# Two transformer blocks in one kernel: high-part products first and norm products ahead of low parts at the entries of stages

## The chip, the cores and the metric

One Trainium2 chip, one core. The metric is the time of one execution on the device in microseconds; runs are given by their median. Names of engines: PE is TensorE (PEld its weight loads), DVE is VectorE, ACT is ScalarE, SP is the engine that issues the weight transfers.

## The reference

Two blocks follow each other on a sequence of 256 tokens of width 1024 (the first block has 16 meta tokens more, 272 in all). The first has two layers (a recurrent and a latent attention mixer with a squared-ReLU MLP, then a pooling mixer with an MLP), the second has two layers as below. All is float32.

```python
def rms_norm(x, g):
    xf = x.astype(jnp.float32)
    y = xf * lax.rsqrt(jnp.mean(xf * xf, axis=-1, keepdims=True) + EPS)
    return (y * g.astype(jnp.float32)).astype(x.dtype)

def conv_ffn(h, w_up, w_conv, w_down):
    gate, up = jnp.split(causal_dwconv(h @ w_up, w_conv), 2, axis=-1)
    return (jax.nn.silu(gate) * up) @ w_down

def per_layer_embed(x, p_i, g_pre, w_gate, w_proj, g_post):
    gate = jax.nn.sigmoid(rms_norm(x, g_pre) @ w_gate)
    return rms_norm(gate * (p_i @ w_proj), g_post)

def second_block(...):
    for i in range(DEPTH):
        h = rms_norm(x, g_pre_mix[i])
        if i < N_A_LAYERS:
            mix = short_conv_mixer(h, w_sc_in[i], w_sc_conv[i], w_sc_out[i])
        else:
            j = i - N_A_LAYERS
            if j == 0:
                k, v = shared_kv(x, g_kv, w_kv)
            mix = diff_attention(h, k, v, ...)
        x = x + rms_norm(mix, g_post_mix[i])
        ffn = conv_ffn(rms_norm(x, g_pre_ffn[i]), w_ffn_up[i], w_ffn_conv[i], w_ffn_down[i])
        x = x + rms_norm(ffn, g_post_ffn[i])
        x = x + per_layer_embed(x, p[i], g_pre_ple[i], w_ple_gate[i], w_ple_proj[i], g_post_ple[i])
    return x
```

## The kernel before

Everything stays on chip; X (128 partitions, 8 feature tiles j, tokens) is the residual. The weights stream through in units of 128x1024 elements: SP loads a unit into one of four buffers RAW, ScalarE copies it into the high part WH (line 356), VectorE makes the low part WL as the difference (line 363). A unit is loaded when the low part of four units earlier is done, and a WH buffer is reused when its products of seven units earlier are done.

Activations are split in the same way into a high part UH (ScalarE, `split_hi`, line 548) and a low part UL (VectorE, `split_lo`, line 552). A product of two float32 matrices is three passes on TensorE for each of the eight feature tiles k: high weight by high part, high weight by low part, low weight by high part. Ordinary output tiles are made by `products` (line 380), one tile of 24 passes after the other.

The first four output tiles of a stage are made together by `first_products` (line 425): for each k, the four tiles take their three passes, so that the work can begin when only the first UL are there. One such entry is 8 x 4 x 3 = 96 passes. There are eight: mlp0 at 182 us (272 tokens), mlp1 at 393, sc at 569, ffn0 at 665, gate0 at 853, kv at 886, ffn1 at 1008 and gate1 at 1196 us.

Five of them (ffn0, gate0, kv, ffn1, gate1) follow the norm of the stage before. There TensorE makes the sum of squares by tokens (`root_sum`, `root_begin`, `root_end`, line 474), ScalarE its root (518), VectorE the reciprocal (525), TensorE spreads it over the partitions (`root_spread`, line 532), and `enter_vector` and `enter_scalar` form the new X, its high and low parts and its squares. `add_normed` multiplies the output M of the stage before by the spread norm (line 1928) and adds it to X (line 1931): for the first two tiles singly (128x256), then for pairs (128x512). `square` (447) and `add_squares` (458, 461) prepare the next sum of squares. In the kv entry a second set of parts, XH and XL, with another gain, follows for the queries.

Each engine runs its list in the order in which it is written, and waits on counters: kinds "uh" and "ul" tell of the parts of a tile, "x2" of a new X, "rsp" of the spread norm, "mr" of a multiply. In the entries of the gate stages and of kv, `keep_going` (414) puts filler products into TensorE's list ahead of the entry. Ahead of ffn0 and ffn1 stand products of the layer's embedding (PH, PL) instead. Some tiles have one extra short product ahead (378).

Of the kernel before, what the change touches and what calls it, by code (L numbers as in the profile page):

```python
# [8 lines left out]
T = 272  # L9
NM = 16  # L10
S = 256
# [267 lines left out]
def program(nc, xin, pin, gains, cst, wpack, out):  # L279
# [13 lines left out]
    with ctx:  # L293
# [38 lines left out]
        def g(name, j=0, p=128):  # L332
            return G[0:p, GAT[name] + j:GAT[name] + j + 1]
# [4 lines left out]
        def X_(j, a=NM, b=T):  # L338
            return X[:, j, a:b]
# [26 lines left out]
        def part(n, hi, k, a, b):  # L366
            w = len(units[n][4])
            return (WH if hi else WL)[n % NH][:, k * w + a:k * w + b]
# [48 lines left out]
        def first_products(t, bs, xh, xl, ready, w):  # L417

            for _, n in bs:
                t.wait_ge("wl", n)  # L420
            for k in range(8):
                t.wait_ge(*ready(k))
                for x, (b, n) in enumerate(bs):
                    for p, (hw, x_) in enumerate(((1, xh), (1, xl), (0, xh))):
                        ins = t.e.matmul(PS[:, b, 0:w], part(n, hw, k, 0, 128), x_(k),  # L425
                                         start=k == 0 and p == 0, stop=k == 7 and p == 2)
            return ins


# [21 lines left out]
        def add_squares(v, st, i, p, w):  # L451

            if p == 0:
                return
            v.wait_ge("sq", st, p)
            v.wait_ge(*(("acc", st, p - 1) if p > 1 else ("sq", st, 0)))
            acc = ACC[i][:, :, 0:w]
            v.e.tensor_tensor(acc, acc, SQ[p % 2][:, :, 0:w], ALU.add).then_inc(*v.mark("acc", st, p))
            if p == 3:
                v.wait_ge("acc", st, 3)  # L460
                v.e.tensor_tensor(acc[:, 0, :], acc[:, 0, :], acc[:, 1, :], ALU.add).then_inc(*v.mark("acc", st, 4))
# [88 lines left out]
        def split_lo(v, key, lo, src, gc, hi):  # L550
            v.wait_ge("uh", *key)
            v.e.scalar_tensor_tensor(out=lo, in0=src, scalar=gc, in1=hi.bitcast(f32), op0=ALU.mult,  # L552
                                     op1=ALU.subtract).then_inc(*v.mark("ul", *key))
# [1366 lines left out]
                    split_hi(a, (st, j), UHS[:, j, 0:S], X_(j), g(gain, j))  # L1920
                square(a, st, 0, p, X[:, 2 * p:2 * p + 2, NM:T], S)

        def add_normed(v, st, prev, j, n):

            ms, xs = XM[prev][:, j:j + n, :], X[:, j:j + n, NM:T]
            v.wait_ge("rsp", prev)
            v.wait_ge("m", prev, j + n - 1)
            v.e.tensor_tensor(ms, ms, spread(prev, S).unsqueeze(1).to_broadcast([128, n, S]), ALU.mult).then_inc(
                *v.mark("mr", st, j))
            v.wait_ge("mr", st, j)  # L1930
            v.e.tensor_tensor(xs, xs, ms, ALU.add).then_inc(*v.mark("x2", st, j))
            for i in range(1, n):
                sig.also(("x2", st, j + i), ("x2", st, j))

        def enter_vector(v, st, prev, gain, split=0, ahead=0):
            root_recip(v, prev, S)
            dve_split(v, split)
            for p in range(4):
                if p == 0:
                    add_normed(v, st, prev, 0, 1)  # L1940
                    add_normed(v, st, prev, 1, 1)
                else:
                    add_normed(v, st, prev, 2 * p, 2)
                for j in (2 * p, 2 * p + 1):
                    split_lo(v, (st, j), ULS[:, j, 0:S], X_(j), g(gain, j), UHS[:, j, 0:S])
            dve_split(v, ahead)
            for p in range(4):
                add_squares(v, st, 0, p, S)

        XM = {"sco": M, "do": M, "f0": M, "f1": M, "ple0": MM2, "ple1": MM2}  # L1950
# [1057 lines left out]
```

## Time and profile before

| | us |
|---|---|
| median of 3 runs | 1237.69 |
| lowest, highest | 1235.57, 1239.85 |
| the profiled execution | 1234.66 |
| its span | 1232.8 |
| TensorE busy | 1204.1 |
| VectorE busy | 886.6 |
| ScalarE busy | 734.2 |

The span is the time from the first to the last instruction; 1.9 us of the execution lie around it. Busy times count what an engine works on; a matmul's end is modelled, so that successive matmuls overlap in the rows, and the distance of their starts tells more than their durations. An idle time in a row is the time in which the engine did nothing ahead of that instruction, with the engine that it waited for.

### The profile page before, as it was taken

To read this page: it belongs to the slowest core of one execution; us is meant where nothing else is said; L and a number is where in the kernel's file an instruction comes from. 1 tells how busy PE (TensorE), PEld (TensorE's weight loads), DVE (VectorE), ACT (ScalarE), POOL (GpSimd) and SP (SyncE) were. 2 spreads that over 40 slices of the span, in tenths; PEclk is the share of its full clock that TensorE was granted. 3 is DMA by queue.
4 is the path that set the end of the run, shared out by engine and by line. 5 is a ranking of instruction groups with operands and counts; after the bars stand their busy time and mean duration, and the time that the engine had idled before them with its cause. 6 is when DMAs were issued, how large, how long until landed. Compare 5 with 4: busy or idle time off the path is not lost.

```text
span 1232.8 us, 24212 instructions
## 1 busy us (share of the span) xinstructions
PE 1204.1 (98%) x10122; PEld 1178.7 (96%) x10122; DVE 886.6 (72%) x1464; ACT 734.2 (60%) x1258; POOL 18.6 (2%) x36
## 2 busy tenths in 40 slices
PE   8999999999999999999999999999999999999997
PEld 8999799999999999999999999999889899999996
DVE  6886566765447776454876899956787868999556
ACT  6873456664445766334555666655766866666555
POOL 1120000000000000000000000000000000000000
PEclk9999999999999999999999999999899999999999
DMA  7233154655552666554763666474374236665741
GB/s 273 85 121 100 52 170 146 200 184 183 170 165 87 218 207 190 197 195 130 221 197 122 197 213 211 162 230 136 122 234 160 91 120 186 214 210 170 223 141 35
DMA packets 59753, 205.51 MB, mean 167 GB/s; under 512 B 6739, under 2 KB 9340, under 8 KB 59516
## 3 DMA queue, kind: packets, MB, share of 16 engines
q1 hardware_dynamic: 57536, 201.21, 50.1%
q10 hardware_dynamic: 2108, 2.75, 0.6%
q8 instruction: 80, 1.31, 0.4%
q14 instruction: 29, 0.24, 0.1%
HBM read 202.87 MB, written 1.06 MB: 165 GB/s over the span
## 4 chain that ended last, share of the span: by engine, by line
PE 83%; DVE 8%; ACT 6%; issue 1%; DMA 1%; ACTq 0%; DVEq 0%
PE PS L380 66%; PE PS L425 7%; DVE WL L363 2%; PE PS L392 2%; ACT WH L356 2%; PE PS L2493 1%; PE PS L474 1%; DMA RAW<-wpack 1%; PE PS L532 1%; ACT L544 1%; DMA X<-xin 1%; ACT EE L2651 1%; PE PS L709 0%; PE PS L2560 0%; DVE UL L552 0%
## 5 line engine op out<-in xcount | busy, mean ns | idle before, releaser
L363 DVE TENSOR_TENSOR WL<-RAW,WH 128x1024 fp32r<-128x1024 f32 (+2 forms) x387 | 458.3, 1197 | 207.5 <-ACT WH L356 207.1
L356 ACT ACTIVATE WH<-RAW 128x1024 fp32r<-128x1024 f32 (+2 forms) x387 | 392.4, 1034 | 205.4 <-PE PS L380 178.3
L380 PE MATMUL PS<-UH,WH 128*128 128x256 f32 (+1 forms) x1464 | 411.8, 281 | 6.4 <-DVE WL L363 3.3
L380 PE MATMUL PS<-UH,WL 128*128 128x256 f32 (+1 forms) x1464 | 408.4, 279 | 0.0
L380 PE MATMUL PS<-UL,WH 128*128 128x256 f32 (+1 forms) x1464 | 408.2, 279 | 0.0
L380 PEld LDWEIGHTS PS<-UH,WH 128*128 128x128 f32 x1464 | 274.8, 188 | 7.9 <-issue 3.5
L380 PEld LDWEIGHTS PS<-UL,WH 128*128 128x128 f32 x1464 | 274.9, 188 | 0.0
L380 PEld LDWEIGHTS PS<-UH,WL 128*128 128x128 f32 x1464 | 274.7, 188 | 0.0
L380 PE MATMUL PS<-HH,WL 128*128 128x272 f32 (+1 forms) x512 | 144.5, 282 | 0.0
L380 PE MATMUL PS<-HH,WH 128*128 128x272 f32 (+1 forms) x512 | 144.5, 282 | 0.0
L380 PE MATMUL PS<-HL,WH 128*128 128x272 f32 (+1 forms) x512 | 144.2, 282 | 0.0
L380 PE MATMUL PS<-FH,WH 128*128 128x256 f32 x352 | 97.3, 277 | 0.0
L380 PE MATMUL PS<-FH,WL 128*128 128x256 f32 x352 | 97.2, 276 | 0.0
L380 PE MATMUL PS<-FL,WH 128*128 128x256 f32 x352 | 97.2, 276 | 0.0
L380 PEld LDWEIGHTS PS<-HL,WH 128*128 128x128 f32 x512 | 96.3, 188 | 0.0
L380 PEld LDWEIGHTS PS<-HH,WH 128*128 128x128 f32 x512 | 96.2, 188 | 0.0
L380 PEld LDWEIGHTS PS<-HH,WL 128*128 128x128 f32 x512 | 96.2, 188 | 0.0
L425 PE MATMUL PS<-UH,WH 128*128 128x256 f32 (+1 forms) x240 | 68.9, 287 | 1.8 <-DVE UL L552 1.5
L425 PE MATMUL PS<-UL,WH 128*128 128x256 f32 (+1 forms) x240 | 67.8, 282 | 0.0
L425 PE MATMUL PS<-UH,WL 128*128 128x256 f32 (+1 forms) x240 | 67.7, 282 | 0.0
L380 PEld LDWEIGHTS PS<-FL,WH 128*128 128x128 f32 x352 | 66.1, 188 | 0.0
L380 PEld LDWEIGHTS PS<-FH,WH 128*128 128x128 f32 x352 | 66.1, 188 | 0.0
(421 smaller groups left out, 2053.7 us busy)
## 6 DMA issues: line engine op xcount, KB each, us to landing
RAW<-wpack SPq DMA_DIRECT2D x361, 512.0 KB, 4.2
RAW<-wpack SPq DMA_DIRECT2D x18, 384.0 KB, 3.6
RAW<-wpack SPq DMA_DIRECT2D x6, 256.0 KB, 2.6
C<-cst SPq DMA_DIRECT2D x1, 1072.0 KB, 5.7
HB<-bias_rows ACTq DMA_DIRECT2D x1, 1024.0 KB, 5.3
out<-X SPq DMA_DIRECT2D x4, 256.0 KB, 2.4
X<-xin SPq DMA_DIRECT2D x2, 272.0 KB, 5.7
X<-xin ACTq DMA_DIRECT2D x2, 272.0 KB, 5.8
```

Source lines behind the costliest of these rows:

```text
L356: a.e.activation(WH[n % NH][:, 0:w], RAW[n % NR][:, 0:w], ACT.Copy).then_inc(*a.mark("wh", n))
L363: v.e.tensor_tensor(WL[n % NH][:, 0:w], RAW[n % NR][:, 0:w], WH[n % NH][:, 0:w].bitcast(f32), ALU.subtract).then_inc(*v.mark("wl", n))
L380: ins = t.e.matmul(o, part(n, hw, kw, a, b), x(kx), start=first and not i and not p, stop=last and i == len(kcs) - 1 and p == 2)
L392: ins = t.e.matmul(o, x(kx), part(n, hw, kw, 0, w), start=not i and not p, stop=i == len(kcs) - 1 and p == 2)
L425: ins = t.e.matmul(PS[:, b, 0:w], part(n, hw, k, 0, 128), x_(k), start=k == 0 and p == 0, stop=k == 7 and p == 2)
L474: return t.e.matmul(o, src[:, m, a:z], ONE[:, 0:1], start=start, stop=stop)
L532: ins = t.e.matmul(PS[:, b, a:z], rooted(st, x).to_broadcast([128, 128]), ID[:, 0:z - a], start=True, stop=True)
L544: a.e.activation(SM[:, 60:61], EPS[:, 0:1], func)
L2493: ins = t.e.matmul(PS[:, b, 0:256], x[:, k, 128 * i:128 * i + 128], part(n, hw, kw, 0, 256), start=k == 0 and p == 0, stop=k == 7 and p == 2)
L2651: ins = a.e.activation(e, e, ACT.Exp, bias=s[:, 2 * i + m:2 * i + m + 1], scale=-1.0, accum_out=s[:, 4 + 2 * i + m:5 + 2 * i + m])
```

## The change

In `first_products` each k now waits for the high part alone ("uh") and makes, for each of the four tiles, the pass of the high weight and that of the low weight with the high part; then it waits for the low part ("ul") and makes the four passes with it. In the entries after a norm VectorE's list is written in another order: `add_normed` is cut into `mul_normed` and `add_normed`; from the second pair on, the multiply of the next pair stands ahead of the low part of the even tile of the last pair, and the add between that low part and the one of the odd tile. The first sum of squares (`add_squares` of pair 1) stands ahead of the last two low parts.

```diff
             for k in range(8):
+                t.wait_ge("uh", *ready(k)[1:])
+                for b, n in bs:
+                    t.e.matmul(PS[:, b, 0:w], part(n, 1, k, 0, 128), xh(k), start=k == 0, stop=False)
+                    t.e.matmul(PS[:, b, 0:w], part(n, 0, k, 0, 128), xh(k), start=False, stop=False)
                 t.wait_ge(*ready(k))
-                for x, (b, n) in enumerate(bs):
-                    for p, (hw, x_) in enumerate(((1, xh), (1, xl), (0, xh))):
-                        ins = t.e.matmul(PS[:, b, 0:w], part(n, hw, k, 0, 128), x_(k),
-                                         start=k == 0 and p == 0, stop=k == 7 and p == 2)
+                for b, n in bs:
+                    ins = t.e.matmul(PS[:, b, 0:w], part(n, 1, k, 0, 128), xl(k), start=False, stop=k == 7)
             return ins
...
-            for p in range(4):
-                if p == 0:
-                    add_normed(v, st, prev, 0, 1)
-                    add_normed(v, st, prev, 1, 1)
-                else:
-                    add_normed(v, st, prev, 2 * p, 2)
-                for j in (2 * p, 2 * p + 1):
-                    split_lo(v, (st, j), ULS[:, j, 0:S], X_(j), g(gain, j), UHS[:, j, 0:S])
+
+            def low(j):
+                split_lo(v, (st, j), ULS[:, j, 0:S], X_(j), g(gain, j), UHS[:, j, 0:S])
+
+            for j in range(2):
+                mul_normed(v, st, prev, j, 1)
+                add_normed(v, st, prev, j, 1)
+            for p in range(1, 4):
+                mul_normed(v, st, prev, 2 * p, 2)
+                low(2 * p - 2)
+                add_normed(v, st, prev, 2 * p, 2)
+                low(2 * p - 1)
+            add_squares(v, st, 0, 1, S)
+            low(6)
+            low(7)
             dve_split(v, ahead)
-            for p in range(4):
+            for p in (2, 3):
                 add_squares(v, st, 0, p, S)
```

On VectorE at the entry of ffn0 there stands before, from the add of tile 1 on (M is multiplied by the norm, X is the sum, UL the low part, WL a weight unit, ACC the sum of squares):

```order
L1931 TENSOR_TENSOR X<-X,M 128x256
L552 SCALAR_TENSOR_TENSOR UL<-X,G,UH 128x256 x2
L1928 TENSOR_TENSOR M<-M,PS 128x512
L1931 TENSOR_TENSOR X<-X,M 128x2x256
L552 SCALAR_TENSOR_TENSOR UL<-X,G,UH 128x256 x2
L1928 TENSOR_TENSOR M<-M,PS 128x512
L1931 TENSOR_TENSOR X<-X,M 128x2x256
L552 SCALAR_TENSOR_TENSOR UL<-X,G,UH 128x256 x2
```

Both low parts of a pair stand together, behind its add and ahead of the next multiply. In the changed kernel the same place reads:

```order
L1937 TENSOR_TENSOR X<-X,M 128x256
L1930 TENSOR_TENSOR M<-M,PS 128x512
L554 SCALAR_TENSOR_TENSOR UL<-X,G,UH 128x256
L1937 TENSOR_TENSOR X<-X,M 128x2x256
L554 SCALAR_TENSOR_TENSOR UL<-X,G,UH 128x256
L1930 TENSOR_TENSOR M<-M,PS 128x512
L554 SCALAR_TENSOR_TENSOR UL<-X,G,UH 128x256
L1937 TENSOR_TENSOR X<-X,M 128x2x256
L554 SCALAR_TENSOR_TENSOR UL<-X,G,UH 128x256
```

A multiply and an add of the following pair now stand between and ahead of the low parts. On TensorE the first k of the same entry (WH3 to WH6 and WL3 to WL6 are the four weight units) is before:

```order
L425 MATMUL PS<-UH,WH3 128x256
L425 MATMUL PS<-UL,WH3 128x256
L425 MATMUL PS<-UH,WL3 128x256
L425 MATMUL PS<-UH,WH4 128x256
L425 MATMUL PS<-UL,WH4 128x256
L425 MATMUL PS<-UH,WL4 128x256
```

The second pass already needs the low part. After the change the four passes with UL stand last in a k:

```order
L424 MATMUL PS<-UH,WH3 128x256
L425 MATMUL PS<-UH,WL3 128x256
L424 MATMUL PS<-UH,WH4 128x256
L425 MATMUL PS<-UH,WL4 128x256
L424 MATMUL PS<-UH,WH5 128x256
L425 MATMUL PS<-UH,WL5 128x256
L424 MATMUL PS<-UH,WH6 128x256
L425 MATMUL PS<-UH,WL6 128x256
L428 MATMUL PS<-UL,WH3 128x256
L428 MATMUL PS<-UL,WH4 128x256
L428 MATMUL PS<-UL,WH5 128x256
L428 MATMUL PS<-UL,WH6 128x256
```

The number of passes is the same, 96 in an entry; the low part of a k is first needed eight passes later.

## Rows read from the trace of the kernel before

**Rows 1.** The page: busy time by engine, and the chain that ended last.
```profile
PE 1204.1 (98%) x10122; PEld 1178.7 (96%) x10122; DVE 886.6 (72%) x1464; ACT 734.2 (60%) x1258; POOL 18.6 (2%) x36
...
PE 83%; DVE 8%; ACT 6%; issue 1%; DMA 1%; ACTq 0%; DVEq 0%
```

**Rows 2.** Line 425: idle time ahead of it until whom, us, times.
```profile
  DVE UL L552: 1.9, 5
```

**Rows 3.** The chain in order of time, entries ffn0 and ffn1: start, us, what.
```profile
664.75 11.66 PE PS L425 x96
...
1007.81 11.67 PE PS L425 x96
```

**Rows 4.** Timeline of DVE, ffn0: start, us, what, [idle before, releaser].
```profile
664.12 0.48 DVE L552 SCALAR_TENSOR_TENSOR UL<-X,G,UH 128x256 fp32r<-128x256 f32 x1
664.78 0.48 DVE L552 SCALAR_TENSOR_TENSOR UL<-X,G,UH 128x256 fp32r<-128x256 f32 x1 [0.18 <-ACT UH L548]
665.18 0.68 DVE L1928 TENSOR_TENSOR M<-M,PS 128x512 f32<-128x512 f32 x1
665.90 0.69 DVE L1931 TENSOR_TENSOR X<-X,M 128x512 f32<-128x512 f32 x1
667.16 0.89 DVE L552 SCALAR_TENSOR_TENSOR UL<-X,G,UH 128x256 fp32r<-128x256 f32 x2 [0.58 <-ACT UH L548]
```

**Rows 5.** Timeline of ACT, ffn0.
```profile
663.45 0.51 ACT L548 ACTIVATE UH<-X,G 128x256 fp32r<-128x256 f32 x1 [1.10 <-DVE X L1931]
...
666.62 0.91 ACT L548 ACTIVATE UH<-X,G 128x256 fp32r<-128x256 f32 x2 [0.81 <-DVE X L1931]
```

**Rows 6.** Timeline of PE, ffn0: the product ahead, the entry's first, the next tile's.
```profile
664.34 0.28 PE L380 MATMUL PS<-PH,WL 128*128 128x256 f32 x1
664.75 0.36 PE L425 MATMUL PS<-UH,WH 128*128 128x256 f32 x1
...
676.25 0.28 PE L380 MATMUL PS<-UH,WH 128*128 128x256 f32 x1
```

**Rows 7.** Timelines of PE, ACT and DVE, gate0: fillers, first product, root sum, parts.
```profile
851.57 0.40 PE L414 MATMUL PS<-ONE 128*128 128x256 f32 x2
852.59 0.36 PE L425 MATMUL PS<-UH,WH 128*128 128x256 f32 x1 [0.62 <-DVE UL L552]
...
864.26 0.58 PE L474 MATMUL PS<-ONE,ACC 128*128 128x1 f32 x4
...
851.29 0.51 ACT L548 ACTIVATE UH<-X,G 128x256 fp32r<-128x256 f32 x1 [1.92 <-DVE X L1931]
...
863.69 0.42 DVE L461 TENSOR_TENSOR ACC<-ACC 128x256 f32<-128x256 f32 x1
```

**Rows 8.** kv: timelines of PE and DVE; last, one stretch with PE's granted clock.
```profile
898.63 0.50 PE L474 MATMUL PS<-ONE,ACC 128*128 128x1 f32 x4
899.38 0.39 PE L380 MATMUL PS<-UH,WH 128*128 128x256 f32 x1 [0.24 <-DVE WL L363]
...
904.11 0.71 PE L532 MATMUL PS<-ID,RS 128*128 128x128 f32 x4 [1.72 <-DVE RS L525]
...
885.23 0.48 DVE L552 SCALAR_TENSOR_TENSOR UL<-X,G,UH 128x256 fp32r<-128x256 f32 x1
...
897.32 0.87 DVE L552 SCALAR_TENSOR_TENSOR XL<-X,G,XH 128x256 fp32r<-128x256 f32 x2
...
903.90 0.16 DVE L525 RECIPROCAL RS<-RS 128x2 f32<-128x2 f32 x1
...
882.00:888.70 6.70, 6.32 (x23) 4.82 (x24) 5.48 (x12) 5.39 (x14) 0.00 (x0) 0.50 0.49 162
```

**Rows 9.** Timeline of PE, sc: the entry's first product.
```profile
568.71 0.36 PE L425 MATMUL PS<-UH,WH 128*128 128x256 f32 x1 [0.24 <-DVE UL L552]
```

**Rows 10.** The chain in order of time: long runs in mlp1 and sc's output.
```profile
407.98 157.79 PE PS L380 x1392
...
639.82 19.81 PE PS L380 x168
```

More of the change, by code:

```diff
@@ L1921, in enter_scalar, with mul_normed @@
                 square(a, st, 0, p, X[:, 2 * p:2 * p + 2, NM:T], S)
-        def add_normed(v, st, prev, j, n):
-            ms, xs = XM[prev][:, j:j + n, :], X[:, j:j + n, NM:T]
+        def mul_normed(v, st, prev, j, n):
+            ms = XM[prev][:, j:j + n, :]
             v.wait_ge("rsp", prev)
@@ L1929, in add_normed @@
                 *v.mark("mr", st, j))
+        def add_normed(v, st, prev, j, n):
+            ms, xs = XM[prev][:, j:j + n, :], X[:, j:j + n, NM:T]
             v.wait_ge("mr", st, j)
```

## The prediction

> **What bounds the kernel now.** I read the page's summary and its chain of work first. TensorE is busy for 98% of the span, and 83% of the chain that ended last lies on it [rows 1]. So only what holds TensorE up counts, and the next view is who holds it up at the line that is changed. The products of the eight stage entries, line 425, lost 1.9 us in five places while a low part was waited for [rows 2]; the reader is to see that this list knows only idle time, not what a late start does behind it. The chain in order of time then shows the entries as whole pieces of 96 products [rows 3].
>
> The five entries that follow a normed sum (before the two ffn stages, the two gate stages and the keys) run a loop on three engines. VectorE multiplies the pair by the norm and adds it to X, ScalarE makes the two high parts, VectorE makes the two low parts, and only then the next pair begins. A pair takes 667.16 - 664.78 = 2.4 us the first time and 2.79 us afterwards, and 0.58 us of it is VectorE waiting for ScalarE [rows 4]. ScalarE in its turn waits 0.81 us for the next X [rows 5]. TensorE needs 24 products for a pair, 24 x 0.118 = 2.83 us. The two rates are nearly equal, so TensorE stalls at the start and loses a little at each pair: at ffn0 the first product of the entry starts 0.41 us after the last embedding product, where 0.12 us is normal [rows 6].
>
> **The change, part 1: VectorE's order.** Nothing is added or removed: the same five multiplies, five adds, eight low parts and three sums of squares. In a pair the cover for the 0.58 us is now the next multiply. By start-to-start spacings (multiply to the add that needs it 0.72 us, low part to its neighbour 0.41 us [rows 4]; for a 512-wide operation followed by one that does not need it I take 0.61 us, its 0.68 us less the 0.07 us by which a 0.48 us low part overlaps its successor) a pair becomes 0.61 + 0.41 + 0.61 + 0.41 = 2.04 us. The first low part pays: it stood at 664.12, and now a multiply goes there, so it moves to 664.73 and lands at 665.21. The add of pair 1 moves from 665.90 to 665.14, low part 1 from 664.78 to 665.75. The waits that this adds: a low part waits for its high part with the next add queued behind it. The high part of k = 2 would end at about 666.4 and its low part stands at 666.75, so the queue is not held. Before pair 3 at ffn0 and ffn1 ScalarE has a weight split of 1.04 us that used to sit in its idle time; it now delays the last high parts by some 0.4 us, which TensorE needs 2 us later. I cost it at nothing.
>
> **Part 2: TensorE's order.** For each k eight products need only the high part and four the low part. At ffn0 the high part of k = 0 is made at 663.45 + 0.51 = 663.96 [rows 5], TensorE is free at 664.34 + 0.12 = 664.46 [rows 6], so it starts without a stall; eight products later, at 665.40, it wants the low part, which is there from 665.21 plus 0.15 us (the same distance as from 664.12 + 0.48 to 664.75). It just fits, and every later low part comes 2.04 us a pair against a need of 2.83 us.
>
> - **ffn0, ffn1.** Before: from 664.34 to the first product behind the entry at 676.25, 11.91 us [rows 6]. After: 97 spacings without a stall. TensorE has two spacings for products of this shape: 157.79 us / 1392 = 0.1134 us and 19.81 us / 168 = 0.1179 us [rows 10]; which one a stretch has changes at disturbances. 97 of them are 11.0 or 11.4 us. I take the slower, since the embedding products just ahead run at it: gain 0.48 us, twice (ffn1 shows the same 11.67 us piece [rows 3]). The faster end is 0.9 us each.
> - **gate0, gate1.** Here two filler products end early, at 851.57 + 0.24 = 851.81, and TensorE waits until 852.59 [rows 7]. The high part ends at 851.29 + 0.51 = 851.80, so the start comes at 851.95. The low part of k = 0 is made 0.61 us later than before and is usable at 853.20, eight products end at 852.97: a new stall of 0.23 us. Then 88 products at 0.118: the root sum stands at 863.6 instead of 864.26. Gain 0.64 us, twice; at the faster spacing 1.0 us. VectorE's last sum of squares, which ended at 864.11 [rows 7] and held that root sum by 0.2 us, ends some 2.8 us earlier.
> - **kv.** TensorE loses nothing inside this entry, but VectorE does: from 885.23 to its first XL at 897.32 are 12.09 us [rows 8]. The same work by the spacings above, six wide ones of 0.61, eight low parts of 0.40 and 2.4 us of sums, is 9.3 us, so VectorE is 2.8 us earlier at the reciprocal of 903.90, on which TensorE waited 1.72 us at 904.11 [rows 8]. ScalarE's splits that feed the XL run ahead of it by the same loop. What is late next is TensorE itself: its root sum stands at 898.63, the following 24 products no longer wait for a weight split (they started at 899.38) and would start at 899.0, and 24 x 0.118 later it is 901.9. So the line of 904.11 moves to 901.9: gain 2.2 us, the largest term.
> - **sc.** Its X is summed elsewhere; only TensorE's order changes. The product at 568.71 had 0.24 us of idle ahead [rows 9], or 0.24 + 0.28 - 0.11 = 0.40 us against a normal spacing. The high part of k = 0 is there by 567.7. Gain 0.40 us.
> - **mlp0, mlp1.** mlp0 has a late first product by 0.1 us, mlp1 none: 0.1 us in all.
>
> Sum: 2 x 0.48 + 2 x 0.64 + 2.2 + 0.4 + 0.1 = 4.9 us. Does it reach the end? Behind ffn0 the chain of waits runs from TensorE's norm products through ScalarE's copy, its table load and a weight split back to TensorE, so it starts from the point that moves. Behind gate0 it passes a weight transfer, whose buffer is released by VectorE after the same root. I take all of it as passed on.
>
> **The rivals.** (a) *The gain is swallowed behind the entries.* The gate stages and the attention are chains over ScalarE, VectorE and transfers; if one of their waits has a root that does not move, gate0 and most of kv are lost and 0.96 + 0.64 + 0.5 = 2.1 us remain: 1235.6 us. Against it: each chain that I followed starts at a root sum or spread of TensorE.
>
> (b) *The half clock in front of kv.* From 882.0 to 888.7 TensorE had half its clock, 1.2 instead of 2.4 GHz, a mean of 0.50 [rows 8], after a quiet stretch behind the gate stage. Products there are 0.213 us apart. After the change this quiet stretch comes about 1.7 us earlier in the run. If the clock comes back when it did, 8 more products of kv are slow: 8 x 0.095 = 0.8 us, and since TensorE is now what is late at 901.9, all of it counts; if it comes back still later, some 16 products and 1.5 us. Then the gain is 4.1 to 3.4 us and the time 1233.6 to 1234.3 us. In the other direction at most 0.6 us more is won, since VectorE's reciprocal bounds it at 901.3. The Trainium skill, "TensorE: Matmul & The Clock Gate", section "What's actually happening", says that the activity watch runs freely and does not start anew with a kernel, so that the place of a clock change is not tied to the work; by that rule this rival is open in both directions. One profile cannot show it.
>
> (c) *The slower spacing settles in a long run; the change ends slower.* mlp1 has 1392 products at 0.1134 us behind its entry and no wait in that run [rows 10]. If the new order of the entry leaves TensorE in the other spacing there, it costs 1392 x 0.0045 = 6.2 us, more than the sum: 1237.69 - 4.9 + 6.2 = 1239.0 us; with the shorter runs of sc and mlp0 up to 1242. It decides as soon as the spacing behind 408 us reads 0.118. Against it: mlp1 has no stall today and gets none, and the spacing changes there at the norm products, which stay.
>
> (d) *The change doesn't do what it says:* if low parts still come last because ScalarE paces the pairs, kv keeps its 904.11 and only the starts are won, about 2.3 us: 1235.4 us. ScalarE's own work for a pair is 0.91 us of high parts plus 0.61 us of squares and 0.64 us or less of fills, 2.2 us against 2.04, so it paces at worst by 0.1 us a pair.
>
> **How the numbers follow.** The profiled execution took 1234.66 us with a span of 1232.8 us; the median of the runs is 1237.69 us, 3.0 us above it. 4.9 us off the median give 1232.8 us. I give the forecast (around 4.9 us, over the bound) 0.55, (b) 0.20, half of it on each side of the bound, (a) and (d) together 0.18, (c) 0.07. The bound is 0.3%, 3.7 us, about what a measurement of this kernel can tell from no change. Faster by over 0.3%: 0.55 + 0.10 = 0.65. Within: 0.10 + 0.18 + 0.03 of (c) = 0.31. Slower: the other 0.04 of (c), where sc and mlp0 join in. The range goes from all entries at the faster spacing (2 x 0.43 + 2 x 0.36 more, and 0.6 at kv, 2.2 us in all: 1230.6) to (a) at 1235.6, and 1.5 us further at both ends, since the runs before lie 2.1 us to either side of their median: 1229.1 to 1237.1 us.
>
> **What would show it.** Right: line 425 and its successors without idle time at sc, ffn0 and ffn1, pieces of about 11.4 us; a pair of low parts every 2.0 to 2.2 us on VectorE; the norm products of kv about 15.8 us behind the start of its entry instead of 18.0; the idle time ahead of them gone. Wrong: idle time of TensorE for a high or low part at k of 2 or more, a root spread of kv that still waits for VectorE, a spacing of 0.118 us in mlp1, or the same 2 us of idle found again later in the attention.

## The result and the profile after

The changed kernel takes 1228.53 us, median of 6 executions (1227.26 to 1231.22); the kernel before, run beside it, 1235.84 us (6 executions, 1234.83 to 1239.85). The ratio is 0.994, 95% interval 0.9927 to 0.9954: 7.3 us faster, where 4.9 us were forecast. The profiled execution took 1228.74 us with a span of 1226.9 us, 5.9 us less than the one before. So the direction was right, and so was the place of most of the gain; the time came out below the range of 1229.1 to 1237.1 us.

The page of the kernel after, busy time and chain [rows 1]:

```profile
PE 1203.0 (98%) x10122; PEld 1179.0 (96%) x10122; DVE 883.4 (72%) x1464; ACT 734.2 (60%) x1258; POOL 18.6 (2%) x36
...
PE 85%; ACT 6%; DVE 6%; DMA 1%; issue 1%; ACTq 0%; DVEq 0%
```

TensorE's work is the same to 1.1 us, but 85% of the chain that ended last lies on it instead of 83%, and VectorE's share of that chain went from 8% to 6%. Line 425 of before is now three lines: 424 and 425 (high part with the high and the low weight), and 428 (low part). The idle time ahead of line 428, by whom was waited for [rows 2]:

```profile
  DVE UL L554: 0.4, 2
```

1.9 us in five places became 0.4 us in two; these two are the gates. TensorE at the entry of ffn0, at the first low part of gate0, and at kv (root sum, norm products), in the first profile of after [rows 6 to 8]:

```profile
662.31 0.28 PE L380 MATMUL PS<-PH,WL 128*128 128x256 f32 x1
662.42 0.28 PE L424 MATMUL PS<-UH,WH 128*128 128x256 f32 x1
...
673.38 0.28 PE L380 MATMUL PS<-UH,WH 128*128 128x256 f32 x1
...
851.20 0.28 PE L425 MATMUL PS<-UH,WL 128*128 128x256 f32 x1
851.46 0.74 PE L428 MATMUL PS<-UL,WH 128*128 128x256 f32 x4
...
895.83 0.50 PE L476 MATMUL PS<-ONE,ACC 128*128 128x1 f32 x4
...
899.10 0.61 PE L534 MATMUL PS<-ID,RS 128*128 128x128 f32 x4
```

At ffn0 the first product follows the last embedding product after 0.11 us instead of 0.41 us, and the entry takes 10.96 us instead of 11.50 us. At gate0 the first low part comes 0.26 us behind the product ahead of it, where 0.12 us is normal, and the second 0.22 us behind the first (851.68 us; the row above merges the four). At kv the norm products stand without a wait, 3.27 us behind the root sum instead of 5.48 us. VectorE at ffn0 (every second low part) and at kv [rows 4, 8]:

```profile
662.75 0.48 DVE L554 SCALAR_TENSOR_TENSOR UL<-X,G,UH 128x256 fp32r<-128x256 f32 x1
...
664.74 0.48 DVE L554 SCALAR_TENSOR_TENSOR UL<-X,G,UH 128x256 fp32r<-128x256 f32 x1
...
883.55 0.48 DVE L554 SCALAR_TENSOR_TENSOR UL<-X,G,UH 128x256 fp32r<-128x256 f32 x1
...
892.19 0.88 DVE L554 SCALAR_TENSOR_TENSOR XL<-X,G,XH 128x256 fp32r<-128x256 f32 x2
...
898.76 0.16 DVE L527 RECIPROCAL RS<-RS 128x2 f32<-128x2 f32 x1
```

A pair takes 1.99 us (forecast 2.04), and from the first UL of kv to its first XL are 8.64 us instead of 12.09 us (forecast 9.3).

**A ledger.** All kernels that hold the same 10122 products can be laid beside each other: the start of TensorE's n-th product in one profile, less its start in the first profile of before, is its lead. The table gives how much the lead grew from one place to the next, in us (plus is a gain; the columns are profiles of experiments told below; E9 is the kernel before again, E5 and E10 are the kernel after again). An example from the rows: the norm products of kv start at 904.11 us before and 899.10 us after, a lead of 5.01 us.

```
from (us of before), place     forecast  after    E5    E10 |    E9 |    E1     E2     E3
  0  up to mlp0                    0     +0.17  -0.47  -0.40 | -0.72 | +0.50  +0.46  -0.14
182  mlp0 entry                  0.1     +0.19  +0.19  +0.19 | +0.01 | +0.19  -0.55  +0.19
393  mlp1 entry                    0     +0.41  +0.41  +0.41 | +0.41 | +0.41  +0.41  +0.41
568  sc entry                    0.40    +0.49  +0.49  +0.49 | -0.41 | +0.49  -0.41  +0.49
580  sc, its output                0     +0.77  +0.01  +0.79 | +0.77 | +0.79  +0.78  +0.77
664  ffn0 entry                  0.48    +0.84  +0.48  +0.46 | -0.06 | +0.46  -0.53  +0.60
676  ffn0 behind it                0     -1.26  -1.18  -0.02 | -0.01 | -0.40  +0.01  -0.53
852  gate0 entry, root sum       0.64    +0.78  +1.13  +1.16 | -0.02 | -0.01  -0.25  -0.03
866  gate0's rest, kv            2.2     +2.73  +3.52  +2.68 | +0.25 | -1.14  +0.91  +2.65
905  attention, do                 0     -0.09  -1.82  -0.94 | -1.44 | -0.08  -0.53  -0.38
1007 ffn1 entry                  0.48    +0.83  +0.48  +0.47 | -0.09 | +0.43  -0.12  +0.44
1019 ffn1 behind it                0     +0.06  -0.05   0.00 | -1.30 | -0.45  +0.05  -0.45
1195 gate1 entry, root sum       0.64    +0.78  +1.20  +0.78 |  0.00 |  0.00  +0.19   0.00
1207 gate1's rest (to 1222)        0     -0.31  -0.02   0.00 | -0.31 | -0.01  -0.31  -0.29
     lead at 1222                4.9      6.39   4.36   6.06 | -2.93 |  1.18   0.11   3.73
```

The rows join end to end, so that nothing is left out between them; in mlp0 and mlp1 the lead moves by 0.01 us at most behind the entry. In the first profile of after the span shows 0.5 us less than the lead at 1222 us. 0.36 us of it go in the last products, which now run at half clock. Windows near the end, of after and then of before (the third number from the end is TensorE's mean granted clock, 1.00 for 2.4 GHz and 0.50 for half of it):

```profile
1218.00:1220.00 2.00, 0.71 (x4) 0.41 (x2) 1.22 (x2) 1.62 (x5) 0.00 (x0) 0.50 0.00 0
```
```profile
1224.00:1226.00 2.00, 0.59 (x4) 0.40 (x4) 1.33 (x3) 2.00 (x6) 0.00 (x0) 1.00 0.00 0
```

### The profile page after: what moved, and what is told of

It reads as the page before. It is cut to its first block, busy times and chain, and to the rows that moved or that the text cites. A ratio compares the mean times of both kernels' runs of the same rounds, so it can differ in the third digit from the quotient of the medians.

```text
span 1226.9 us, 24212 instructions
## 1 busy us (share of the span) xinstructions
PE 1203.0 (98%) x10122; PEld 1179.0 (96%) x10122; DVE 883.4 (72%) x1464; ACT 734.2 (60%) x1258; POOL 18.6 (2%) x36
## 4 chain that ended last, share of the span: by engine, by line
PE 85%; ACT 6%; DVE 6%; DMA 1%; issue 1%; ACTq 0%; DVEq 0%
PE PS L380 68%; PE PS L424 2%; PE PS L428 2%; PE PS L425 2%; PE PS L392 2%; DVE WL L363 2%; ACT WH L356 1%; DMA RAW<-wpack 1%; PE PS L476 1%; PE PS L2506 1%; PE PS L534 1%; ACT EE L2664 1%; ACT L546 1%; DMA X<-xin 1%; PE PS L711 0%
## 5 line engine op out<-in xcount | busy, mean ns | idle before, releaser
L380 PE MATMUL PS<-UH,WH 128*128 128x256 f32 (+1 forms) x1464 | 412.4, 282 | 5.7 <-DVE WL L363 3.1
L380 PE MATMUL PS<-UH,WL 128*128 128x256 f32 (+1 forms) x1464 | 409.0, 279 | 0.0
L380 PE MATMUL PS<-UL,WH 128*128 128x256 f32 (+1 forms) x1464 | 408.8, 279 | 0.0
L380 PEld LDWEIGHTS PS<-FH,WL 128*128 128x128 f32 x352 | 66.1, 188 | 0.0
L424 PE MATMUL PS<-UH,WH 128*128 128x256 f32 (+1 forms) x240 | 59.1, 281 | 0.0
L425 PE MATMUL PS<-UH,WL 128*128 128x256 f32 (+1 forms) x240 | 58.8, 280 | 0.0
```

The costliest lines, as they stand in the source:

```text
L380: ins = t.e.matmul(o, part(n, hw, kw, a, b), x(kx), start=first and not i and not p, stop=last and i == len(kcs) - 1 and p == 2)
L424: t.e.matmul(PS[:, b, 0:w], part(n, 1, k, 0, 128), xh(k), start=k == 0, stop=False)
L425: t.e.matmul(PS[:, b, 0:w], part(n, 0, k, 0, 128), xh(k), start=False, stop=False)
```

## Experiments

**Theory A:** the starts of the entries belong to TensorE's order, the gain at kv to VectorE's; the parts add up. Its rival: one of the two orders does everything. **Theory B**, formed from the ledger's lines with no forecast: the two spacings of TensorE's products (0.113 and 0.118 us from start to start, called the faster and the slower rate below) and the half clock ahead of kv fall anew in each execution. Its rival: they belong to the program.

### E1, TensorE's order alone

```diff
-            for j in range(2):
-                mul_normed(v, st, prev, j, 1)
...
+            for p in range(4):
+                if p == 0:
+                    add_normed(v, st, prev, 0, 1)
...
```
(`enter_vector` as before, `first_products` as after.)

> TensorE's new order of products alone; VectorE keeps the order of before. Theory A (the starts of the entries belong to TensorE's order, the 2.8 us at kv to VectorE's): the starts at sc, ffn0, ffn1, gate0 and gate1 are without the wait for a low part, about 0.5 + 2 x 0.5 to 0.95 + 2 x 0.64 to 0.9 us = 2.8 to 4.2 us, with mlp1's entry 0.4 us more; at kv the wait of about 1.7 us for VectorE's reciprocal at the root spread stays or grows by what TensorE is early. In all 2.8 to 4.6 us faster than the kernel before, 1.3 to 4 us slower than the kernel after. Rival (TensorE's order alone does everything): like the kernel after, 5.7 to 7.3 us faster than before, and the wait at the root spread of kv gone.

Measured: 1233.49 us (11 executions) against 1234.69 us of the kernel before, ratio 0.9992, interval 0.9983 to 1.0. The gain is 1.2 us by the medians and at most 1.7 parts in 1000, 2 us, by the interval, where Theory A asked for 2.8 to 4.6 us. TensorE in its profile, at the root sums of gate0 and gate1 and at the norm products of kv:

```profile
861.84 0.58 PE L476 MATMUL PS<-ONE,ACC 128*128 128x1 f32 x4 [0.53 <-DVE ACC L463]
...
1206.15 0.58 PE L476 MATMUL PS<-ONE,ACC 128*128 128x1 f32 x4 [0.66 <-DVE ACC L463]
...
902.82 0.71 PE L534 MATMUL PS<-ID,RS 128*128 128x128 f32 x4 [1.72 <-DVE RS L527]
```

The gate entries do start 0.63 us earlier, but their end now waits for VectorE's last sum of squares; in the ledger both gates stand at 0.00. The wait of 1.72 us at kv [rows 8] stays to the hundredth. So the rival falls, TensorE's order does not do everything; and Theory A is wrong in its sum, since at the gates the order does not keep what it wins. Part of what this one profile lacks is not the order's: 1.14 us went ahead of kv's first product, where TensorE had half its clock for some 10 us instead of 6.8 us (see E5).

### E2, VectorE's order alone

```diff
-                t.wait_ge("uh", *ready(k)[1:])
-                for b, n in bs:
-                    t.e.matmul(PS[:, b, 0:w], part(n, 1, k, 0, 128), xh(k), start=k == 0, stop=False)
...
+                for x, (b, n) in enumerate(bs):
+                    for p, (hw, x_) in enumerate(((1, xh), (1, xl), (0, xh))):
...
```

> VectorE's new order alone; TensorE keeps the order of before (high, low, high for each product). Theory A: at ffn0, ffn1, gate0 and gate1 the first low part comes 0.6 us later, so each of these starts loses about 0.6 us, the later stalls inside the entries go (-0.3 us each); kv gains 2.8 us. In all 0.5 to 2.0 us faster than before. Rival (VectorE's order does nothing, the rest is TensorE's): the time of before or up to 2.4 us slower, with the wait at the root spread of kv unchanged at 1.7 us.

Measured: 1233.88 us (12 executions), ratio 0.9996, interval 0.9985 to 1.0007: no difference. TensorE at the first products of ffn0 and gate0 and at the norm products of kv; last, the idle time ahead of line 425 by releaser:

```profile
664.70 0.36 PE L425 MATMUL PS<-UH,WH 128*128 128x256 f32 x1 [0.78 <-DVE UL L552]
...
853.02 0.36 PE L425 MATMUL PS<-UH,WH 128*128 128x256 f32 x1 [1.24 <-DVE UL L552]
...
903.38 0.61 PE L532 MATMUL PS<-ID,RS 128*128 128x128 f32 x4
...
  DVE UL L552: 4.3, 5
```

The wait at kv's norm products is gone, as Theory A says: they stand 15.45 us behind the entry's first product instead of 17.97 us. But every entry after a norm starts later, 1.24 us of idle time at gate0 instead of 0.62 us [rows 7], since the multiply of the next pair now stands ahead of the first low part and TensorE's second product needs that part: 4.3 us in five places instead of 1.9 us. This profile, too, had half clock for some 10 us ahead of kv, and lost 1.6 us there, so its ledger shows less of the gain at kv than there is; its losses at mlp0 and in sc's entry lie where the edit changes nothing, and belong to the execution. Together, the medians of E1 and E2 win 1.2 + 0.8 = 2.0 us, neither clear of nothing; the change that has both wins about 7 us. The rows show how: TensorE's order alone ends in a wait for VectorE at the root sums of the gates, VectorE's order alone begins with a wait for the low part, and in the change neither wait is left, but for the 0.4 us ahead of the low parts of the gates.

### E3, VectorE's new order at kv only

```diff
+            if st != "kv":
+                for p in range(4):
+                    n = 2 if p else 1
+                    for j in range(2 * p, 2 * p + 2, n):
+                        mul_normed(v, st, prev, j, n)
+                        add_normed(v, st, prev, j, n)
+                    low(2 * p)
+                    low(2 * p + 1)
...
+                return
```

> TensorE's new order everywhere, VectorE's new order in the entry of kv alone; the ffn and gate entries keep VectorE's old order. Theory A: everything that VectorE's order is worth is at kv, so this is as fast as the kernel after, and the gate entries lose the stall of 0.27 us in front of their first low part (it comes 0.6 us earlier): 0.3 to 1.3 us faster than after, the larger number where the products behind that stall also change from 0.118 to 0.113 us. Against it: a pair takes VectorE 2.79 us in the old order and TensorE 24 x 0.1134 = 2.72 us, so at the faster spacing the ffn entries may lose about 0.1 to 0.3 us each. Rival (the new order is needed in all entries): ffn and gate entries lose 0.5 us or more each, 2 us slower than after.

Measured: 1231.09 us (6 executions), ratio 0.9974, interval 0.9963 to 0.9985; the kernel after has 0.994 to 0.9946. That is 3.6 us below the kernel before, about half of what the change wins. So Theory A's form of it (all that VectorE's order is worth is at kv) is wrong. TensorE at the root sum of gate0 and the norm products of kv:

```profile
862.49 0.58 PE L476 MATMUL PS<-ONE,ACC 128*128 128x1 f32 x4 [0.65 <-DVE ACC L463]
...
899.80 0.61 PE L534 MATMUL PS<-ID,RS 128*128 128x128 f32 x4
```

kv has its 2.65 us, and both gates stand at zero again. So 2 x 0.8 to 1.2 us of VectorE's order are at the gates' root sums, by way of the sums of squares. The ffn entries lose at most 0.4 us by it.

### E4, the first low part early

```diff
+            low(0)
             for p in range(1, 4):
                 mul_normed(v, st, prev, 2 * p, 2)
-                low(2 * p - 2)
+                if p > 1:
+                    low(2 * p - 2)
```

> The kernel after with one step of VectorE moved: the first low part stands ahead of the multiply of the second pair, in all entries. Theory A: the stall of 0.27 us in front of the first low product of gate0 and gate1 goes, 0.5 us in all, and if it is what puts the 88 products behind it at 0.118 instead of 0.113 us, another 0.4 us each: 0.5 to 1.3 us faster than after. Rival (that stall comes from ScalarE's high part, or the spacing is not tied to it): no difference from after, the stall or the spacing of 0.118 us stays.

Measured: 1227.52 us (5 executions), ratio 0.994, interval 0.9927 to 0.9953, the same as after. TensorE at gate0:

```profile
850.82 0.28 PE L425 MATMUL PS<-UH,WL 128*128 128x256 f32 x1
850.93 0.64 PE L428 MATMUL PS<-UL,WH 128*128 128x256 f32 x4
```

The gap of 0.26 us is gone (0.11 us from one to the next), as expected, but the products behind it stay at 0.118 us at both gates, so the stall is not what sets the spacing (in E5 the stall was there, and both gates ran at 0.113 us). 0.24 us for each gate, from 11.62 to 11.38 us, is less than the scatter of the executions.

### E5 and E10, the kernel after again; E9, the kernel before again

Nothing is edited in these; each gives a second or third profile.

> The changed kernel once more, beside the others of this series. Theory B (the two spacings of TensorE's products, 0.113 and 0.118 us, are set anew at each disturbance and fall differently from execution to execution): the waits and their places are as in the first profile, but some of the long runs of products have the other spacing, so the span moves by up to 1.3 us for 288 products and 0.4 us for an entry. Rival (the spacing belongs to the program): each run of products has the spacing that it had, within 0.001 us, and the span is the same within 0.3 us. Time 5.7 to 8.5 us below the kernel before in both cases.

> The changed kernel a third time. Theory B: the waits at the entries are those of the two profiles so far (none at sc; 0.18 us or none at ffn0 and ffn1; 0.25 to 0.27 us at the first low part of the gates), while the spacings behind them fall anew; its time lies 6 to 8.5 us below the kernel before. Rival: one of the two profiles so far was the rule, and this one repeats it in every run of products.

> The kernel before once more, with a second profile. Theory B (spacings of 0.113 or 0.118 us and the length of the half clock ahead of the keys fall anew in each execution): its stalls at the entries are those of the first profile (0.41 us at ffn0, 0.9 us at gate0, the wait for VectorE at the root spread of the keys), but some long runs of products, such as the 288 products before 722 us, or the half clock of 6.8 us, come out otherwise, and its time lies up to 3 us above the first profile's 1234.66 us. Rival (the spacings belong to the program): the same spacing in each run of products.

Measured: E5 1229.82 us (6 executions) against 1236.78 us, ratio 0.9946, interval 0.993 to 0.9961; E10 1228.51 us (4) against 1235.63 us, 0.9942, 0.992 to 0.9964; E9 1236.23 us (10), 0.9999, 0.9985 to 1.0013. The gain was measured three times, 7.3, 7.0 and 7.1 us. The waits at the entries stayed as they were, as expected (in E10 0.27 and 0.25 us at the first low part of the gates; in E9 1.73 us at kv's norm products). The chain in order of time, runs of products whose length is count times spacing: sc's output (x168) and ffn0's tiles (x288) in the first profile of after, then mlp1 in it; the same two runs in E5; in E10; then mlp1's entry and the runs of ffn0 and ffn1 in E9 [rows 3, 10]:

```profile
638.58 19.08 PE PS L380 x168
686.93 33.94 PE PS L380 x288
407.21 160.50 PE PS L380 x1416
```
```profile
639.20 19.81 PE PS L380 x168
688.65 33.94 PE PS L380 x288
```
```profile
639.15 19.07 PE PS L380 x168
687.92 32.67 PE PS L380 x288
```
```profile
393.57 11.00 PE PS L425 x96
689.87 32.69 PE PS L380 x288
1034.24 33.94 PE PS L380 x288
```

33.94 / 288 is 0.1178 us, 32.67 / 288 is 0.1134 us, and one program has both, in different executions. The kernel before had 11.41 us at mlp1's entry in its first profile and has 11.00 us in its second, so the 0.41 us of the ledger there belong to the first profile, not to the change. Theory B holds for the spacings, and its rival falls. The half clock, as windows of 870 to 895 us (the third number from the end is TensorE's mean granted clock), of before, after, E5 and E1:

```profile
870.00:895.00 25.00, 23.11 (x168) 21.36 (x168) 19.85 (x40) 17.73 (x35) 0.00 (x0) 0.86 0.36 121
```
```profile
870.00:895.00 25.00, 23.34 (x171) 21.58 (x170) 21.68 (x47) 21.60 (x44) 0.00 (x0) 0.86 0.47 148
```
```profile
870.00:895.00 25.00, 23.02 (x193) 21.78 (x191) 22.27 (x46) 21.65 (x43) 0.00 (x0) 1.00 0.45 147
```
```profile
870.00:895.00 25.00, 23.43 (x160) 21.67 (x159) 18.49 (x40) 16.56 (x34) 0.00 (x0) 0.80 0.32 105
```

E5 has no half clock there at all. It gains 3.52 us instead of 2.73 us in this part of the ledger, and then VectorE is what is late. TensorE of E5, the entry's first product and the norm products of kv:

```profile
883.64 0.36 PE L424 MATMUL PS<-UH,WH 128*128 128x256 f32 x1 [0.45 <-ACT UH L550]
...
899.53 0.71 PE L534 MATMUL PS<-ID,RS 128*128 128x128 f32 x4 [1.36 <-DVE RS L527]
```

E1 has half clock for longer (0.80) and loses 1.14 us, all of it ahead of kv's first product, although no wait there became longer. A third place that falls either way is the first head of the attention. TensorE's transposes there, in the first profile of after and in E10:

```profile
924.74 0.52 PE L2527 MATMUL PS<-ID,EE 128*128 128x128 f32 x3 [0.32 <-DVE EE L2781]
```
```profile
924.93 0.52 PE L2527 MATMUL PS<-ID,EE 128*128 128x128 f32 x3 [1.13 <-DVE EE L2781]
```

The kernel before shows a small and a large wait as well, no idle time in the first profile and 1.13 us in E9; in E5 it was 1.41 us. What decides it stays open.

### E6, the sums of squares last

```diff
-            add_squares(v, st, 0, 1, S)
             low(6)
             low(7)
             dve_split(v, ahead)
-            for p in (2, 3):
+            for p in range(4):
```

> The changed kernel with one part of VectorE's new order undone: the three sums of squares stand behind all low parts again, as before; the multiplies stay ahead of the low parts. Theory C (what frees the root sums of the gates and the keys is the shorter pair, by 2.8 us for an entry): no difference from the kernel after, within 0.5 us, no wait at the root sums. Rival (moving the first sum ahead is what frees them): the root sums of gate0 and gate1 wait again, 0.3 to 0.9 us each, and the time is 0.6 to 1.8 us above the kernel after.

Measured: 1231.61 us (5 executions), ratio 0.9965, interval 0.9951 to 0.9978. VectorE's last sum of gate0 in its profile (in the first profile of after it stood at 859.22 us):

```profile
859.91 0.43 DVE L463 TENSOR_TENSOR ACC<-ACC 128x256 f32<-128x256 f32 x1
```

It ends at 860.34 us, 1.8 us ahead of the root sum at 862.15 us, so no root sum waits and the rival falls in its mechanism: the shorter pairs free the root sums, not the sum that was moved. The median is nevertheless 1.8 us above E5's, as far as the rival asked, with intervals that overlap, while the two profiled executions took 1230.45 us (E6) and 1230.68 us (E5). E6's profile has both ffn runs of 288 products at the slower rate (33.94 us each), which the moved sum does not touch. The 0.5 us of Theory C is missed; whether that is the scatter of five and six executions or belongs to this order stays open.

### E7, E8, E11 and E12: throw-away products

The kernel already has short products of 192 columns ahead of some runs, whose results are thrown away. The question is whether one more of them sets the spacing of the run behind it. E7 is the kernel after with one more in the sixth pair of units of both ffn stages:

```diff
-        SHORT_UP = ({3: 192, 4: 192, 10: 192}, {3: 192, 4: 192, 10: 192})
+        SHORT_UP = ({3: 192, 4: 192, 5: 192, 10: 192}, {3: 192, 4: 192, 5: 192, 10: 192})
```

> The changed kernel with one more throw-away product of 192 columns, at the start of the sixth pair of units of both ffn stages. Theory B (a short product lets the run behind it fall into the spacing of 0.113 us): the products from the sixth pair on to 720 us run at 0.113 us, 1.1 us less than in the first profile of after, if that execution has them at 0.118 us; it costs about 0.13 us in each stage. So between 0.3 us slower and 1 us faster than the kernel after. Rival (the spacing is set by something else, such as which units and buffers are read): these products stay at 0.118 us, 0.3 us slower.

Measured: 1228.12 us (5 executions), ratio 0.9935, interval 0.9922 to 0.9947. The runs ahead of the new product and behind it, in both stages of E7; then the same part of both stages in E8, which lacks it:

```profile
687.93 5.48 PE PS L380 x48
693.49 27.23 PE PS L380 x240
...
1027.98 5.68 PE PS L380 x48
1033.75 27.25 PE PS L380 x240
```
```profile
686.83 33.94 PE PS L380 x288
...
1025.93 33.94 PE PS L380 x288
```

27.23 / 240 is 0.1135 us in both stages, against 0.118 us in both stages of E8. In ffn1 the products ahead of the new one ran at 0.118 us and those behind it at 0.1135 us, so there the run turned at the short product; in ffn0 they ran at 0.113 us already. More than this one turn E7 does not show: in the profiles without the new product, too, 15 of 22 runs of 288 have the faster rate.

E8 is E4 with a short product in the gate entries, ahead of the last bank's first product:

```diff
+                    if short and k == 0 and b == bs[-1][0]:
+                        t.e.matmul(PS[:, b, 0:short], part(n, 1, k, 0, 128), xh(k)[:, 0:short], start=True, stop=True)
```

> The kernel with the first low part early (the stalls of the gates gone), and in the entries of gate0 and gate1 alone one throw-away product of 192 columns ahead of the last bank's first product. Theory B: the entries of the gates, 90 products at 0.118 us in every profile so far in which they begin behind a wait, fall to 0.113 us: 0.4 us less each, less 0.13 us for the product; with the products behind them (70, 0.3 us) up to 0.6 us each. 0.3 to 1.2 us faster than the kernel without it. Rival: spacing unchanged, 0.3 us slower.

Measured: 1228.61 us (6 executions), ratio 0.9941, interval 0.9924 to 0.9958. The gate entries took 11.10 and 11.12 us with the product added, against 11.38 us in E4; only in gate1 did the rate turn at the product, in gate0 it had turned just ahead of it. The time is not below E4's 0.994, so the 0.3 to 1.2 us that were expected are not shown; and without such a product 6 of 12 gate entries of the new order ran at 0.113 us too (both in E5 and E7, one each in E10 and E6).

E11 has E8 and E7's product, E12 more of them (ffn and kv entries, sc's output).

> First low part early, a throw-away product in the entries of the gates, and one more in the sixth pair of units of both ffn stages. If the parts add up: 2 x 0.5 us at the gates and about 1 us in the ffn stages below the kernel after, 1225.5 to 1228 us, 8 to 10 us below the kernel before; never 287 products in a row at 0.118 us in an ffn stage. Rival (the spacings only move elsewhere): within 0.5 us of the kernel after.

> The combined kernel with throw-away products in the entries of ffn0, ffn1 and of the keys too, and one more in the output of sc. Each costs 0.1 to 0.13 us and saves up to 0.45 us (entries, 100 products) or 0.7 us (output of sc, 168 products) where the spacing was 0.118 us. Expected within 0.5 us of the combined kernel, with all of these runs at 0.113 us. Rival: they stay at 0.118 us in some, and it is 0.5 us slower.

Measured: E11 1227.78 us (4 executions), ratio 0.9938, interval 0.992 to 0.9956; E12 1227.11 us (4), 0.9936, 0.9916 to 0.9955. E7, E8, E11 and E12 lie at or under the kernel after (0.994 to 0.9946), none by more than its interval: no version was shown to beat it, and E11's parts were not shown to add up. In E11 and E12 all four ffn runs have the faster rate, as expected, but one gate entry of E11 and the kv entry of E12 stayed at 0.118 us behind the short product. The starts of the products around all the short ones at these places, in all fourteen profiles, say how often it works. Behind 32 short products that had the slower rate ahead of them, 20 times the faster rate followed and 12 times the slower one: 7 and 7 ahead of the runs of 288 products, 7 and none behind them, 3 and 3 ahead of sc's output, 3 and 2 at the products that were added. A run at the faster rate stayed so, but for one behind a gap of 0.19 us (the 48 products of E7 in ffn1). So a short product can turn a run to the faster rate, and does not do so every time.

## Why the prediction came out as it did

The forecast was 1237.69 - 4.9 = 1232.8 us; measured were 1235.84 - 7.3 = 1228.5 us. The 4.3 us between them are 1.85 us of the starting point and 2.4 us of gain. The mechanism held: the waits at the entries and at kv went as the forecast said. What failed are sizes in its sum, above all the rate of TensorE's products, which it took as the slower one at every place, and the kv entry, which it costed at nothing.

**The starting point.** The median of the kernel before came from three executions, 1235.57 to 1239.85 us. Later executions beside the other kernels have medians of 1234.69 (24), 1236.78 (11) and 1235.63 us (13). The range moved its ends by 1.5 us for this, though it named 2.1 us as the distance of the runs from their median; the median itself moved by 1.85 us. The profiled execution, 1234.66 us, would have been the nearer starting point, by luck: in E9 the profiled one took 1237.56 us.

**The gain.** The mean of the three profiles of after less the mean of the two of before, from the ledger, beside the forecast: mlp0 and mlp1 0.4 (0.1), sc 0.7 (0.40), ffn0 0.62 (0.48), gate0 1.03 (0.64), kv 2.85 (2.2), ffn1 0.64 (0.48), gate1 0.92 (0.64); 7.15 us in all against 4.9, and the three measured gains are 7.0 to 7.3 us. Of the 2.2 us that the forecast lacks, the ffn and gate entries have 1.0, kv 0.65, sc 0.3 and mlp0 and mlp1 0.3. The stretches behind the entries scatter by up to 1.8 us, but their means add up to -0.1 us and do not carry the gain.

- **ffn0, ffn1, gates: the step that failed is "I take the slower".** Both ends were right. The ffn entries won 0.83 to 0.84 us or 0.46 to 0.48 us (forecast 0.9 and 0.48), the gates 1.13 to 1.20 us or 0.78 us (1.0 and 0.64). But the spacing falls anew, 2 of 6 ffn entries and 3 of 6 gate entries got the faster one, and the sum had taken the slow end at all places as if it were a property of the stretch. The new stall at the gates came as forecast, but in two gaps: 0.26 and 0.22 us where 0.118 us each is normal make 0.24 us, the forecast's 0.23 us, and E4 without it is 0.24 us shorter.
- **kv: the step that failed is the entry, costed at nothing; luck has a share in it.** From the root sum to the norm products the gain is 5.48 - 3.27 = 2.21 us, the forecast 2.2 us to the hundredth, and from E9 to E10 it is 2.2 us again (5.38 to 3.18 us). E10's two rows are:

```profile
895.28 0.50 PE L476 MATMUL PS<-ONE,ACC 128*128 128x1 f32 x4
...
898.46 0.60 PE L534 MATMUL PS<-ID,RS 128*128 128x128 f32 x4
```

  But the entry ahead of it got shorter as well, from 12.49 and 12.57 us in the two profiles of before to 11.96, 12.34 and 11.09 us in the three of after. "TensorE loses nothing inside this entry" was true of waits only: its time also depends on the rate (0.113 us in after and E5, 0.118 us in E10; 0.118 us in before, 0.113 us in E9) and on how many of its products run at half clock (none in E5), and both fall anew. Whether the new order has a share in the shorter entry is not shown.
- **sc: a short count.** A start behind a wait costs more than the gap: in the profile of before, the second product comes 0.19 us behind the first instead of 0.11 us, so 0.49 us go and not 0.40 us. The other 0.2 us of the 0.7 us is the spacing in E9.
- **mlp1: chance.** The 0.41 us belong to one execution of before.
- **VectorE's pair** (2.04 us, measured 1.99) and the order of what comes late were right: low parts at the gates alone, no idle time at sc, ffn0 and ffn1. The part on the gates said that VectorE's last sum "held that root sum by 0.2 us" and would end earlier; E1 and E3 show that without this 0.5 to 0.7 us would wait there. So the gate term hung on this condition, which the forecast told as a remark.

**The rivals.** (a) The gain is swallowed behind the entries: not in after, but it is what happens in E1, at the gates' root sums; the forecast looked for the swallowing wait behind the entry, and it stands at its end. (b) The half clock ahead of kv: in the first profile of after it began 2.6 us earlier, with the work, and cost nothing new. The Trainium skill, "TensorE: Matmul & The Clock Gate", section "What's actually happening", has the activity watch run freely, so that the place of a clock change is not tied to the work; the three profiles of the kernel after agree, with mean clocks of 0.86, 1.00 and 0.86 in the same stretch of one program. So (b) was open in both directions, as written, and it moved the time by about 1 us either way (0.8 us won at kv in E5, 1.1 us lost in E1). The forecast's "at most 0.6 us more" without the half clock was near: E5 won 0.8 us more at kv, and then waited for VectorE, as it said. (c) The slower spacing in mlp1: not seen, 160.50 / 1416 is 0.1133 us in the first profile of after and in all others. (d) The change doesn't do what it says: false, the 1.72 us at kv are gone.

## What to carry to other kernels

When a producer and a consumer are both reordered, each order alone can be worth nothing: here each half removed the wait that the other half made, 1.2 and 0.8 us alone (neither clear of nothing) and 7 us together, and the place to look is the end of the stage, where the slower engine's last step is waited for. A term that can fall at either of two rates is better entered at a mean over what several traces show than at one end for all places. Take the starting time from as many executions as there are, and a second profile of the unchanged kernel before a stretch's rate is taken for its own.

## What the runs showed of the hardware

At full clock TensorE's products of 256 columns, each with its own weights, run at 0.1134 or 0.1178 us from start to start, and a run can keep its rate for hundreds of products (1416 in mlp1 in the first profile of after). Which of the two it has is not fixed by the program: the 288 products of ffn0 took 32.67 us in one profile of the kernel after and 33.94 us in two. Behind a product of 192 columns a run can turn from 0.1178 to 0.1134 us, as in ffn1 of E7, but it need not, as in one gate entry of E11: 20 of 32 did.

The stretch at half clock ahead of kv was absent in two profiles (E5, E12), was 3.4 us long in E8, 6.8 us in before and after, and some 10 us in E1 and E2, while TensorE's work there was nearly the same; and with no half clock VectorE was what kv waited for, 1.36 us in E5 and 1.10 us in E12. The mean granted clock, which is on record for every execution, goes the same way: of the 58 later executions of the kernel before, the 13 at 0.995 took 1235.0 us on average, the four at 0.990 and 0.991 took 1237.4 us, and the one at 0.997 took 1231.86 us.

The two rates, the half clock and the attention's 1 us are of the size of the scatter, in which the executions of one kernel lie 1.5 to 9.5 us apart here; how much each has in a given unprofiled execution was not measured.
